# Gate products of a recurrent stage in whole groups with repeated columns, and six constant products ahead of tile 1

**Profile.** One profiled execution on the slowest core, in us unless ns is written; L12 is line 12 of the kernel. 1 busy time (PEld: TensorE's weight loads), 2 busy tenths in 40 slices (PEclk: granted clock), 3 DMA queues, 4 the chain that ended last, 5 costly groups with the idle time before them and its releaser, 6 DMA issues. The chain is left out here.

```text
span 1637.6 us, 33360 instructions; the slowest of 8 cores (1611.8 to 1637.6 us)
## 1 busy us (share of the span) xinstructions
PE 1555.7 (95%) x14852; PEld 1436.4 (88%) x14852; DVE 701.9 (43%) x1316; ACT 414.5 (25%) x773; POOL 74.2 (5%) x85
## 2 busy tenths in 40 slices
PE   9999999999999999999999998895899999889997
PEld 7999999999999999998799964764787877789996
DVE  4434525445254452546834134356455545322114
ACT  5211111111111111114611032344344533321003
POOL 0000000000000000000000013212110111000000
PEclk9999999999999999999999999796577969988998
DMA  5211111111111111112322524525111201066880
GB/s 161 78 39 40 52 64 40 39 39 52 65 39 39 39 52 65 52 52 68 102 78 78 172 57 138 164 43 171 53 41 42 67 28 42 22 223 223 293 297 25
DMA packets 60991, 140.66 MB, mean 86 GB/s; under 512 B 14824, under 2 KB 30224, under 8 KB 60560
## 3 DMA queue, kind: packets, MB, share of 16 engines
q1 hardware_dynamic: 58112, 128.57, 24.3%
q0 software_dynamic: 2304, 9.44, 1.8%
q10 hardware_dynamic: 432, 0.52, 0.1%
HBM read 131.85 MB, written 6.64 MB: 85 GB/s over the span
## 5 line engine op out<-in xcount | busy, mean ns | idle before, releaser
L99 PE MATMUL f_psg<-f_u_hi,f_w_hi 128*128 128x344 f32 (+1 forms) x672 | 219.2, 326 | 3.6 <-DVE f_u_lo L317 3.6
L100 PE MATMUL f_psg<-f_u_lo,f_w_hi 128*128 128x344 f32 (+1 forms) x672 | 214.9, 320 | 0.0
L101 PE MATMUL f_psg<-f_u_hi,f_w_lo 128*128 128x344 f32 (+1 forms) x672 | 214.7, 319 | 0.0
L99 PE MATMUL f_psu<-f_u_hi,f_w_hi 128*128 128x344 f32 (+1 forms) x672 | 214.6, 319 | 0.0
L100 PE MATMUL f_psu<-f_u_lo,f_w_hi 128*128 128x344 f32 (+1 forms) x672 | 214.2, 319 | 0.0
L101 PE MATMUL f_psu<-f_u_hi,f_w_lo 128*128 128x344 f32 (+1 forms) x672 | 214.0, 318 | 0.0
L99 PE MATMUL f_psd<-f_hid_hi,f_w_hi 128*128 128x344 f32 (+1 forms) x528 | 170.9, 324 | 2.2 <-DVE f_w_lo L769 1.5
L100 PE MATMUL f_psd<-f_hid_lo,f_w_hi 128*128 128x344 f32 (+1 forms) x528 | 168.6, 319 | 0.0
L101 PE MATMUL f_psd<-f_hid_hi,f_w_lo 128*128 128x344 f32 (+1 forms) x528 | 168.5, 319 | 0.0
L753 ACT ACTIVATE f_w_hi<-f_raw 128x1024 fp32r<-128x1024 f32 x63 | 65.5, 1054 | 372.6 <-PE f_psg L101 143.2
L990 DVE TENSOR_TENSOR c_x<-c_x,f_psd 128x344 f32<-128x344 f32 (+1 forms) x240 | 122.3, 510 | 63.2 <-PE f_psd L101 62.9
(11 more groups left out here) (436 smaller groups left out, 2220.8 us busy)
## 6 DMA issues: line engine op xcount, KB each, us to landing
ws_raw<-in_tail_units SPq DMA_DIRECT2D x92, 512.0 KB, 5.0
f_raw<-in_ffn_gu SPq DMA_DIRECT2D x42, 512.0 KB, 4.4
f_raw<-in_ffn_d SPq DMA_DIRECT2D x22, 512.0 KB, 3.6
ws_raw<-in_w_in_units SPq DMA_DIRECT2D x16, 512.0 KB, 8.5
f_raw<-in_w_in_units SPq DMA_DIRECT2D x12, 512.0 KB, 3.7
proj<-c_x SPq DMA_DIRECT2D x9, 516.0 KB, 2.9
c_old<-in_x SPq DMA_DIRECT2D x12, 344.0 KB, 3.3
f1y_raw<-in_w_in_units SPq DMA_DIRECT2D x8, 512.0 KB, 4.7
```

The costliest lines, as they stand in the source:

```text
L99: pe.matmul(out, w_hi, x_hi, start=start, stop=False)
L100: pe.matmul(out, w_hi, x_lo, start=False, stop=False)
L101: return pe.matmul(out, w_lo, x_hi, start=False, stop=stop)
```

**Timings so far.**

| what | us |
|---|---|
| median of 3 runs | 1660.39 (1654.86 to 1721.14) |
| the profiled execution's own time | 1639.46 |
| its span, slowest core (core 1) | 1637.6 |
| spans of the 8 cores | 1611.8 to 1637.6 |
| mean granted TensorE clock of the cores | 0.933 (core 1) to 0.950 (core 3) |
| TensorE busy, core 1 | 1555.7 |
| VectorE, ScalarE, GpSimd busy, core 1 | 701.9, 414.5, 74.2 |

**Reference program.**

```python
h += 0.5 * rms(swiglu(rms(h)))
u = rms(h)
c_q, c_kv, k_pe, rw, gates = split(u @ w_in)     # gates: 2 x 1024 columns
A = mla(c_q, c_kv, k_pe)                         # attention over latents
B = rwkv7(token_shift(rw), state)                # per token t, per head:
#   S = S * w_t + (S a_t) b_t^T + v_t k_t^T ;  y_t = S r_t
h += rms((sigmoid(g_a) * A + sigmoid(g_b) * B) @ w_out)
h += 0.5 * rms(swiglu(rms(h)));  h += rms(sigmoid(rms(h) @ w_g) * (p @ w_p))
```

**Modification.** The two gate blocks of a period are no longer spread: the nine jobs of one block stand together behind the third hop, those of the other behind the sixth. Each product of the first four blocks streams its 132 columns three times (396 columns, into three places of the bank), and each of the later twelve twice (264); only the first 132 are read. At the end of period 0, ahead of tile 1's solve, TensorE gets six products of a constant 128x128 matrix with 512 constant columns (`starts`) into the gates' bank; nobody reads them.

```diff
         if i == 0:
-            return self.merged(self.solve_of(0) + self.halves_of(0), fill)
+            return self.merged(self.solve_of(0) + self.halves_of(0), fill) + [("idle", n, 0) for n in range(6)]
...
             for m, x in enumerate([now[1], now[0], now[2]] if k == 0 else now, 3 * k):
                 out += [job for job in x if job not in late]
-                out += units[m * len(units) // (3 * n):(m + 1) * len(units) // (3 * n)]
+                if m % 9 == 8:
+                    out += units[m // 9 * 9:m // 9 * 9 + 9]
...
+    @staticmethod
+    def again(gate):
+        return 3 if gate < 4 else 2
...
-    BY_NONE = ("rowv", "sv", "rksum", "own_gate")
+    BY_NONE = ("rowv", "sv", "rksum", "own_gate", "idle")
...
+                if kind == "idle":
+                    pe.matmul(bank[:, 0:FULL], env.block_ones[:, :], starts[:, 0:FULL],
+                              start=True, stop=True)
+                    continue
                 if kind == "own_gate":
                     if a == 0:
                         stream.ready(pe, t)
                         wait(pe, gate_out, t)
-                    mm = pe.matmul(bank[:, 0:W], stream.block(t, a), near_u[:, a, :], start=a == 0, stop=a == KC - 1)
+                    again = plan.again(t)
+                    mm = pe.matmul(bank[:, 0:again * W], stream.block(t, a),
+                                   near_u[:, a:a + 1, :].broadcast_to([P, again, W]), start=a == 0, stop=a == KC - 1)
```

More of the change, by code:

```diff
@@ L2219, in place_banks @@
         fixed = {"rowv": self.ROW_BANK, "row": self.ROW_BANK, "u": self.U_BANK, "sv": self.STATE_BANK,
-                 "state": self.STATE_BANK, "own_gate": self.GATE_BANK}
+                 "state": self.STATE_BANK, "own_gate": self.GATE_BANK, "idle": self.GATE_BANK}
         free = self.BANKS - self.FIXED_BANKS
         self.pe_jobs = [j for j in self.jobs if j[0] in self.BY_ACT + self.BY_DVE + self.BY_NONE]
-        self.index = {job: n for n, job in enumerate([j for j in self.pe_jobs if j[0] != "own_gate"])}
+        self.index = {job: n for n, job in enumerate([j for j in self.pe_jobs if j[0] not in ("own_gate", "idle")])}
         self.act_count, self.dve_count, act, dve = {}, {}, 0, 0
@@ L2312, in first_solving @@
         def first_solving(jobs):
-            return next(job for job in jobs if job[0] not in TILE_PREP and job[0] != "own_gate")
+            return next(job for job in jobs if job[0] not in TILE_PREP and job[0] not in ("own_gate", "idle"))
         def wait_done(eng, job):
```

**Outcome.** New time over old: 1.0227, so slower.

The changed kernel took 1696.24 us (median of 5 runs, 1689.8 to 1721.76) against 1654.88 us before (5 runs, 1654.65 to 1721.14): 1.0227 times as long, 95% interval 1.0192 to 1.0263. In some executions the cores of one die run at a lower granted clock for long stretches, so the ratio compares the runs without that.

A forecast was written before the change was run, and what follows sets the result against it. TensorE was taken to bound the slowest core from 1137 to 1400 us, busy 248 of 263. Clock gain 35 us less, columns and waits 17 more: 18 off 1660, giving 1642 us, range 1618 to 1668.

The forecast's parts named there:

- the gain in clock: TensorE, slowest core, 1137 to 1400 us: wide groups lift most of the first stretch (15 us), half the second's loss (about 20): 35 less.
- factor of 1.6: TensorE on the slowest core: about 130 us of work at half clock takes 130 / 1.6 = 81 at full, 49 less.
- the added columns, 12 us: Gate products on TensorE: 54 us before, 63 with triple and double columns plus 3 for 16 fills, so 12 us more.
- the waits, 5 us: Between the hops, with the gates gone, perhaps 5 us of waits for VectorE and ScalarE show again.
- way to the other side: Narrow products between groups, clock falls after each, longer gates at half clock: 24 us more plus waits, 1680; over 2% slower 0.09.
- The six constant products: Ahead of tile 1 they fall into the 6.68 us TensorE waited for bt, so they cost nearly nothing.

**Why the prediction was wrong.**

The forecast was 1642 us, a gain of 18; measured was a loss of 41 (1654.88 to 1696.24 us). The main cause is that the gate products, wide ones of 132 columns among narrow ones, were taken from between the hops. What is left there is mostly narrow, and the granted clock falls to 1.2 GHz 15 to 19 times per core where it fell 4 to 8 times. Of the 16 groups 8 to 11 begin at 1.2 GHz, so the repeated columns, which were to buy the clock, are themselves streamed partly at 1.2 GHz and buy nothing. The waits that the gates had covered show again, too. The numbers below are the median core's in the stage from tile 1 to the tail, 291 us long before and 335 after, unless another core is named; each kernel has one profiled execution.

- **Step that failed: the gain in clock.** The forecast took it that wide groups would lift most of the first 45 us and half of the rest, worth 35 us. The time at half clock went from 113.5 to 138.6 us instead. By the forecast's own factor of 1.6 between the two speeds, 25 us more at half clock cost about 9 us (an estimate, 25 x 0.6 / 1.6). The columns do work where they are spread: with the same repeats in the old places and no constants, 32.6 us stood at half clock, and the stage took 288.9 us. The same repeats in groups, also without the constants, took 335.3. So placement decides. Grouping with the columns once cost 8.4 us of stage, repeating in the old places took 2.1 us off it, which is within the spread of the cores, and the whole change cost 44.3, of which about 38 us come from their being together (44.3 - 8.4 + 2.1).
- **What held the clock in this stage was columns, not the absence of waits.** With the gates grouped, their columns once, and a constant product of 264 columns in each old place, 41.5 us stood at half clock; with one of 4 columns, 201.7 us, though both kernels left TensorE idle only 20 to 23 us. The Trainium skill, in "TensorE: Matmul & The Clock Gate", section "The HAM clock gate", says that the throttled clock is the default and that activity releases it. These two runs agree that the clock follows what TensorE does, but being busy was not enough: on core 4 it was busy 324 of 346 us with the 4-column products, at a granted clock of 0.71, and 297 of 317 us with the wide ones, at 0.93. The Trainium skill's section "HAM oscillation" on the same page puts the falls of another kernel down to gaps in which TensorE waits. Here filling the gaps with narrow products, idle 43.2 to 23.3 us, brought no fewer falls (13 to 16 before it, 16 to 18 after), so in this stage the measurement decides against gaps as the main cause.
- **Mis-sized: the added columns, 12 us.** At full clock the sum was nearly right. A group of double columns took 3.83 us and one of triple columns 5.59, so 12 x 3.83 + 4 x 5.59 = 68 us, where the forecast had 66 with the fills. But 8 to 11 groups of a core begin at half clock (5.36 us for the same double columns), and the gates of the slowest core took 91.2 us, 23 more than at full clock. On the median core they went from 70.9 to 90.2, 19 more, not 12.
- **Mis-sized: the waits, 5 us.** Idle went from 24.5 to 43.6 us, 19 more. The largest group, 9.8 us in eight waits on the slowest core, is the state chain's product behind a copy that ScalarE reaches late, in four of the eight only after a table load and three exponentials. Two or three gate products had stood there before. With 19 for the waits, 14 for the columns at full clock (68 less the forecast's 54) and the 9 for the clock, 42 of the 44 us are accounted for.
- **The forecast's own sums.** Half of what the rest of the stage loses, 87 us at half clock, is 16 us by its factor of 1.6 and not 20, so its terms give a gain of 14 us and not 18. Its way to the other side, 1660 plus 24 plus 5 us of waits, gives 1689 and not 1680. Neither changes the outcome.
- **The six constant products.** The forecast put them at next to nothing, since they fall into the wait for bt. With groups and repeats that held: the stage is 335.3 us without them and 335.4 with them, and on core 4 the wait for bt ahead of tile 1 shrank from 7.1 to 1.1 us. Alone, ahead of spread gates, they went with a stage 5.0 us longer and a kernel 1.0112 times as long (1.0006 to 1.0217). The higher clock that they bring is given away by the narrow chain of tile 0 right behind them. Whether they cost anything there, and why, was not settled: the cores of the two kernels overlap.
- **The way to the other side was the right one, and too small.** It named narrow products between the groups, a clock that falls after each, and gates at half clock, and priced them at 1680 us. It was written as the less likely case although the trace of the kernel before already held a hint: with gate products in all the hops, the clock fell only 4 to 8 times per core.
- **Outside the stage.** In the pair of profiles the tail, which has the same code, is 10.8 us longer after the change (203.0 to 213.8, median core). There the granted clock stood at 0.81, a value of its own and not a mean of 1.00 and 0.50, for 15 to 49 us per core before and 64 to 114 after. The 59 us more on the median core cost about 11 us (an estimate, 59 x 0.19), which accounts for the difference. In the other kernels here, with the same tail, cores that spent none of it at 0.81 took 196 to 201 us, and those that spent 150 to 215 us at it took 221 to 232, whether or not their gates were grouped. So the tail is not put down to the change; what brings the 0.81 about was not tested. It played no part in the stage, where neither kernel of the pair had any of it.

**What to carry to other kernels.**

In a stage of narrow dependent products, wide independent products spread between them do two jobs: they cover the waits and they keep TensorE's clock up. In this kernel, gathering them into blocks lost much of both. Made wider where they stand, they paid for the added columns in clock (81 us less at half clock for 29 us more of products), though with no net gain. Before redundant work is added for the clock's sake, look at what stands behind it: here the clock was given away in the narrow stretch, even behind six products of 512 columns or eight of 396.

**What the runs showed that was not expected.**

- TensorE can be busy nearly all the time and still drop to 1.2 GHz: with 4-column products between the hops it was busy 324 of 346 us on core 4, with a granted clock of 0.71, the lowest of all these kernels in this stage.
- Two changes that looked small apart in the stage, 8.4 us for the grouping and nothing for the repeats, came to 44.3 us together. Runs of each by itself would have cleared the repeats and shown a fifth of the loss for the grouping.
- The granted clock has a third value, 0.81, which came in long stretches, mostly outside the changed stage (126 us on end in one tail), and made the same tail 25 us longer on some cores than on others of the same execution.
- One product (two records) with 4 columns keeps the next product waiting 0.31 us at full clock, half of what 264 columns do (0.64 us): filling a wait with a narrow product is far from free in time.
